# The first layer's last two tiles of a hybrid transformer taken one after the other instead of together

## The chip, the cores and the metric

The kernel runs on one core of one Trainium2 chip. The metric is the time of one execution in device microseconds (us). A core has a matrix engine (TensorE, PE in the profile; PEld is its weight load), VectorE (DVE), ScalarE (ACT), GpSimd (POOL), and SyncE (SP), which here only issues loads. Each has its own in-order stream of instructions, and they wait for each other on semaphores. Sixteen DMA engines move data between HBM and the on-chip memory.

## The reference, cut to what matters

Two layers over 256 latent tokens and 256 context tokens of width 1024, all in float32. Each layer mixes tokens and then applies a feed-forward part in which each token picks 128 single neurons (8 heads of 16) out of 16384:

```python
def peer_ffn(h, wq, keys, u, v):
    ...
    def one_chunk(xc):
        q = (xc @ wq).reshape(TOKEN_CHUNK, PEER_HEADS, 2, half)
        s = jnp.einsum('thpd,hpkd->thpk', q, keys).astype(jnp.float32)
        s_top, i_top = lax.top_k(s, PEER_TOPK)
        ...
        best_s, best_j = lax.top_k(cand_s, PEER_TOPK)
        idx = jnp.take_along_axis(cand_i, best_j, axis=-1)
        gate = jax.nn.softmax(best_s, axis=-1)
        act = jax.nn.gelu(jnp.einsum('thkd,td->thk', u[idx], xc).astype(jnp.float32), approximate=False)
        return jnp.einsum('thk,thkd->td', (gate * act).astype(v.dtype), v[idx])
```

Ahead of it stand a modulated RMSNorm, an input projection to three groups of heads (a gated long convolution called hyena, windowed attention with 8 query heads, differential attention with 4 heads), one output projection, and a gated residual. Latent tokens attend to latent and context tokens, context tokens only to context. The second layer needs the context only as keys and values, so only latent tokens go through its output projection and feed-forward part. The output is the latent stream after a last RMSNorm.

## The kernel before, in words

Tokens are in four tiles of 128: tiles 0 and 1 (`LAT`) are latent, 2 and 3 (`CTX`) context. `QUEUE` (L63) gives the order in which tiles go through the feed-forward part: (layer 0, tile 2), (0, 0), (0, 1), (0, 3), (1, 0), (1, 1). Each such turn is 128 *items* (`TILE_ITEMS`), one for each head and rank. For an item POOL gathers one row of `peer_u` per token (L1457) into one of 6 rooms of `rows`, VectorE takes its dot product with the token's normed activations in `area_y` (L1873), ScalarE applies gelu to four at a time and makes a 128x64 matrix `diag` of the weights (L1374, L1389), POOL gathers the row of `peer_v` (L1468) into one of 6 other rooms, and TensorE multiplies it with `diag` into an accumulator (L1214). A turn so moves 256 gathers of 128 rows of 4 KB.

All engines step through the same ticks. At tick i the `peer_u` gather of item i is issued, the dot of item i-4 is taken, the `peer_v` gather of item i-8 is issued, and item i-12 is multiplied (`DOT_AT` to `ADD_AT`, L50). The items come in two segments, four turns and two turns, with `between()` in the middle.

Everything else is cut into *units*, tuples such as `("q", l, ts, h, a)`, half a head's query projection for the tiles `ts`. Each unit has a due tick, written out by hand in `first_segment()` (L318) and `second_segment()`: `timed(start, (units, first, last), ...)` spreads units over ticks by the table `COST`. After each tick an engine runs the units that are due (`through`; VectorE a tick late, ScalarE and POOL two). The order of all units, `ORDER`, is the order of the plain weight loads too: `LOADS` lists each slab of 1 MB once per use by a key (`weight_key`), and SP loads the slab three further on into the ring of three when the last user of a slab is done (L810). A slab of kind "out" or "q" holds all 1024 rows of 256 columns; one of kind "rows" holds 256 rows of all 1024 columns.

Work for a turn is done in the turns before it. Attention of a tile (`attention_units`: scores s, transposes pt, products pv, ends tw, t1, t2), its output projection, its norm (m1, m2, m3), transposes (h2) and its first head (q, sc, and tk, the top-k in six parts on VectorE) stand in the turn before the tile's own; heads 1 to 7 come in the tile's own turn, one per 16 items (`later_heads`). POOL's gathers of a head wait for the last part of that head's top-k, which writes `t_gate` (L1537).

Most tiles are taken alone: `row_units` loads three broadcast rows of modulation values from `mod_scr` into `m_row`, which lies over `room_m`, all at once; `mix_units` projects with "rows" slabs (`wk`, L1155); `finish_units` norms. Tiles 1 and 3 of layer 0 are taken together: in turn 1 both have their attention, then `out_units(0, (1, 3))` projects both with "out" slabs (`wo`, L1168), 256 columns each. It needs gate1, a2 and b2 once for latent and once for context tokens, six rows in three buffers, so four are loaded when a buffer is free; in m3 VectorE (L1848, L1851) waits for a2 and b2 of each tile. In turn 2, heads 1 to 7 are computed for both tiles at once, so turn 3 has none.

Turn 0 has the latent projections, the hyena and the attention of tile 0 beside it, turn 2 the norm and the keys and values of context tile 2 for layer 1 (`kv_units(1, (2,))`, items 14 to 26), turn 3 the projections, hyena and attention of tile 0 for layer 1, and turn 4 attention, projection and first head of tile 1 for layer 1.

Rooms that other data leaves free for a time take gathered rows too: `spec` gives two more for `peer_u` rows in the items of `SPEC_U`, and the context half of `qT` one more for `peer_v` rows in the items of `QUERY_V` (L68), once tile 3's last scores are made (the wait at L1466). `rotation` gives each item the room that was used longest ago.

The change also touches `top_k` (L1494, L1502), which looks up by tile where its scores lie, and SP's wait before the keys of layer 1 (`ldk`, L847).

## Time and profile before

| | us |
|---|---|
| median of 3 runs | 2746.98 |
| lowest, highest | 2739.51, 2750.27 |
| the profiled execution, its own time | 2766.64 |
| its span, first to last instruction | 2764.6 |

| engine | busy us | share of the span |
|---|---|---|
| TensorE | 2090.3 | 76% |
| VectorE | 1785.2 | 65% |
| ScalarE | 727.7 | 26% |
| GpSimd | 1735.1 | 63% |
| DMA queue of the gathers (q0), packets' share of 16 engines | | 81.3% |
| DMA queue of the plain loads (q1) | | 12.9% |

The mean granted clock of TensorE is 0.793 of full speed. 974.76 MB are read from HBM, 353 GB/s over the span. The busy share of an engine says how much work it has, not whether it sets the pace; the share and the rate of the DMA engines, stretch by stretch, must be read beside it. One turn of 128 items takes 376 to 410 us (turn 3 apart, whose end runs into `between()`).

### The profile page before, as it was taken

The page shows a single profiled execution, that of the slowest core. Times are in us where ns is not written, and L with a number is a line of the kernel's source. Part 1 is how long each engine was busy: PE and PEld are TensorE (multiplying, and loading weights), DVE is VectorE, ACT ScalarE, POOL GpSimd, SP SyncE. Part 2 cuts the span into 40 slices and gives each one's busy share as a digit, 9 for nine tenths or more (in the row PEclk, how much of TensorE's full clock was granted, in tenths as well). Part 3 has the DMA queues.
Part 4 walks back from the last instruction along what each step waited for, and adds up shares of the span by engine and source line. Part 5 has one row for each costly group of instructions (what it writes and reads, how often), then busy time and mean ns, then how long its engine had stood idle before and what let it go on. Part 6 is the DMA issues. An engine that isn't in the chain of part 4 may idle for free.

```text
span 2764.6 us, 33401 instructions
## 1 busy us (share of the span) xinstructions
PE 2090.3 (76%) x10889; PEld 935.4 (34%) x10889; DVE 1785.2 (65%) x4251; ACT 727.7 (26%) x1842; POOL 1735.1 (63%) x1611
## 2 busy tenths in 40 slices
PE   6997788877887866776755887978687677667665
PEld 3555454323333432332211453334433222222221
DVE  5233787866877667888874466543676767666663
ACT  1111213523544122322221211432242212211121
POOL 1001766767677767777777766771377677677775
PEclk8999888887878976776776998689689677676666
DMA  9755999999999999999999999999699999999997
GB/s 319 266 212 183 386 389 345 376 372 386 377 351 353 399 365 362 383 388 387 370 373 373 376 397 359 345 349 375 215 348 379 401 374 383 386 388 380 352 354 295
DMA packets 322000, 979.41 MB, mean 354 GB/s; under 512 B 29192, under 2 KB 109114, under 8 KB 315302
## 3 DMA queue, kind: packets, MB, share of 16 engines
q0 software_dynamic: 228096, 855.74, 81.3%
q1 hardware_dynamic: 93734, 121.55, 12.9%
q8 instruction: 89, 1.46, 0.2%
q14 instruction: 81, 0.66, 0.1%
HBM read 974.76 MB, written 2.42 MB: 353 GB/s over the span
## 4 chain that ended last, share of the span: by engine, by line
POOL 27%; PE 27%; issue 16%; DMA 15%; DVE 9%; another core or an unknown queue 4%; ACT 1%; SPq 0%; DVEq 0%; POOLq 0%; ACTq 0%
POOL t_rows L1468 12%; POOL t_rows L1457 10%; PE bank L1214 9%; DMA t_rows<-peer_v,t_idx 8%; PE bank L999 4%; PE bank L1183 3%; POOL t_spec L1457 3%; POOL t_qT L1468 2%; DVE t_rows L1873 2%; DMA t_room_m<-mod_scr 2%; PE bank L1155 2%; PE bank L966 2%; PE bank L919 1%; PE bank L1070 1%
## 5 line engine op out<-in xcount | busy, mean ns | idle before, releaser
L1214 PE MATMUL bank<-t_rows,t_diag 64*64 64x512 f32 x5480 | 980.3, 773 | 391.8 <-DMA t_rows<-peer_v,t_idx 228.7
L1468 POOL DMA_INDIRECT t_rows<-peer_v,t_idx x685 | 772.0, 1127 | 333.0 <-issue 170.6
L1873 DVE SCALAR_TENSOR_TENSOR t_rows<-t_rows,t_area_y 128x1024 f32<-128x1024 f32 x600 | 737.1, 1229 | 301.6 <-DMA t_rows<-peer_u,t_idx 241.4
L1457 POOL DMA_INDIRECT t_rows<-peer_u,t_idx x600 | 642.9, 1071 | 312.9 <-issue 206.6
L1389 ACT ACTIVATE t_diag<-t_ident,t_wgt 128x64 f32<-128x64 f32 x768 | 251.8, 342 | 1074.4 <-remote 385.4
L1214 PEld LDWEIGHTS bank<-t_rows,t_diag 64*64 64x64 f32 x5480 | 199.2, 158 | 935.6 <-DMA t_rows<-peer_v,t_idx 486.5
L1873 DVE SCALAR_TENSOR_TENSOR t_spec<-t_spec,t_area_y 128x1024 f32<-128x1024 f32 x168 | 206.5, 1229 | 81.5 <-DMA t_spec<-peer_u,t_idx 68.0
L1183 PE MATMUL bank<-t_h2T,t_ring 128*128 128x128 f32 (+1 forms) x1280 | 225.6, 335 | 18.2 <-issue 17.2
L1183 PEld LDWEIGHTS bank<-t_h2T,t_ring 128*128 128x128 f32 x1280 | 196.3, 221 | 99.8 <-issue 91.4
L1457 POOL DMA_INDIRECT t_spec<-peer_u,t_idx x168 | 183.1, 1090 | 51.2 <-issue 51.2
L999 PE MATMUL bank<-t_hT,t_ring 128*128 128x256 f32 (+1 forms) x816 | 186.9, 385 | 15.5 <-ACT t_hT L1270 7.1
L1214 PE MATMUL bank<-t_qT,t_diag 64*64 64x512 f32 x664 | 132.9, 824 | 57.6 <-DMA t_qT<-peer_v,t_idx 37.9
L999 PEld LDWEIGHTS bank<-t_hT,t_ring 128*128 128x128 f32 x816 | 151.9, 199 | 68.0 <-issue 32.8
L1402 POOL DMA_DIRECT2D t_rows<-w_mod x48 | 25.9, 541 | 208.7 <-PE bank L966 175.0
L1690 DVE TENSOR_REDUCE t_mx<-bank 128x1 f32<-128x512 f32 (+2 forms) x96 | 55.7, 580 | 116.0 <-PE bank L1070 41.3
L1070 PE MATMUL bank<-t_kT,t_qT 64*128 64x512 f32 (+5 forms) x192 | 103.1, 629 | 12.5 <-ACT t_room_m L1313 8.8
L1468 POOL DMA_INDIRECT t_qT<-peer_v,t_idx x83 | 91.5, 1102 | 32.1 <-issue 21.3
L1374 ACT ACT_TABLE_LOAD x83 | 106.5, 1283 | 1.5
L1374 ACT ACTIVATE t_gel<-t_dots 128x4 f32<-128x4 f32 x192 | 38.9, 202 | 254.5 <-DVE t_rows L1873 130.3
L1128 PEld LDWEIGHTS bank<-t_v_sb,t_room_m 128*128 128x128 f32 x480 | 69.5, 218 | 69.9 <-issue 43.7
L1155 PE MATMUL bank<-t_ring,t_hT 128*128 128x512 f32 x128 | 69.4, 693 | 28.0 <-ACT t_hT L1346 13.5
L1128 PE MATMUL bank<-t_v_sb,t_room_m 128*128 128x64 f32 x480 | 78.2, 307 | 14.8 <-ACT t_room_m L1341 8.1
(284 smaller groups left out, 1985.6 us busy)
## 6 DMA issues: line engine op xcount, KB each, us to landing
t_rows<-w_mod POOLq DMA_DIRECT2D x48, 1024.0 KB, 7.7
t_ring<-peer_wq SPq DMA_DIRECT2D x40, 1024.0 KB
t_ring<-w_in SPq DMA_DIRECT2D x33, 1024.0 KB
t_ring<-w_out SPq DMA_DIRECT2D x20, 1024.0 KB
t_rows<-peer_v,t_idx POOLq DMA_INDIRECT x685
t_rows<-peer_u,t_idx POOLq DMA_INDIRECT x600
t_room_m<-mod_scr SPq DMA_DIRECT2D x18, 512.0 KB
t_spec<-peer_u,t_idx POOLq DMA_INDIRECT x168
```

The source lines that it names most:

```text
L999: last = nc.tensor.matmul(ps[:, 0:T * P], w[:, kk, c:c + P], hT[:, kk, 0:T * P], start=kk == 0, stop=kk == KD - 1)
L1070: last = nc.tensor.matmul(ps[:, 0:width], qT[part, t // 2, b, (t % 2) * P:(t % 2 + 1) * P], kT[part, kb, keys], start=True, stop=not masked)
L1128: last = nc.tensor.matmul(ob[:, o * 64:(o + 1) * 64], pT_buf[:, pt_slot(l, t, n) % 2, k * P:(k + 1) * P], v_sb[:, c, col:col + 64], start= ...
L1155: last = nc.tensor.matmul(mix_bank(l, t, half)[:, :], hT[:, 2 * j + kk, 0:P], w[:, kk, half * 512:(half + 1) * 512], start=j == 1 and kk = ...
L1183: last = nc.tensor.matmul(ps[:, 0:W], w[:, kk, a * P:(a + 1) * P], h2T[:, kk, 0:W], start=kk == 0, stop=kk == KD - 1)
L1214: last = nc.tensor.matmul(sum_bank[r][64 * c:64 * c + 64, :], diag[tok, n % DIAGS, :], v_rows[row][tok, c * 512:(c + 1) * 512], start=k == ...
L1374: nc.scalar.activation(gel[:, b, :], dots[:, b, :], ACT.Gelu).then_inc(gelu_done, 1)
L1389: nc.scalar.activation(diag[:, n % DIAGS, :], ident2[:, :], ACT.Copy, scale=wgt[:, n // BATCH % 4, n % BATCH:n % BATCH + 1]).then_inc(diag ...
L1457: pool.indirect_dma_start(u_rows[row], None, A["peer_u"], bass.IndirectOffsetOnAxis(idx[:, t, h, j:j + 1], 0)) \
L1468: pool.indirect_dma_start(v_rows[row], None, A["peer_v"], bass.IndirectOffsetOnAxis(idx[:, t, h, j:j + 1], 0)) \
L1690: done(V.tensor_reduce(mx[:, n:n + 1], at(u)[:, 0:width], AX, ALU.max))
L1873: done(V.scalar_tensor_tensor(out=u_rows[row], in0=u_rows[row], scalar=1.0, in1=area_y[:, t, :], op0=ALU.mult, op1=ALU.mult, accum_out=dot ...
```

## The change

Tiles 1 and 3 of layer 0 are taken apart. Tile 1 has its attention, projection (`mix_units`), norm and first head in turn 1; tile 3 the same in turn 2, a tile's time later. Heads 1 to 7 of tile 1 stay in turn 2 but for one tile, those of tile 3 move to turn 3. The norm, keys and values of context tile 2 for layer 1, which overwrite what tile 3's attention reads, move back in turn 2, from items 2 to 26 to items 62 to 88. The seventh room for `peer_v` rows opens at item 288 (turn 2, item 32) and no longer at item 190 (turn 1, item 62).

```diff
--- before.py
+++ after.py
@@ -65,7 +65,7 @@
 
 
 SPEC_U = [(58, 3 * TILE_ITEMS + 36), (3 * TILE_ITEMS + 86, 6 * TILE_ITEMS)]
-QUERY_V = [(TILE_ITEMS + 62, 6 * TILE_ITEMS)]
+QUERY_V = [(2 * TILE_ITEMS + 32, 6 * TILE_ITEMS)]
 
 
 def rotation(rows, extra):
@@ -317,7 +317,7 @@
 
 def first_segment():
     T = TILE_ITEMS
-    out = later_heads(0, (2,)) + later_heads(1, (0,)) + later_heads(2, (1, 3))
+    out = later_heads(0, (2,)) + later_heads(1, (0,)) + later_heads(2, (1,)) + later_heads(3, (3,))
     hy, at, hd = hyena_units(0, LAT), attention_units(0, 0), head_units(0, (0,), 0)
     mix, fin = sum(mix_units(0, 0), []), finish_units(0, 0)
     out += timed(0, ([u for u in qkv_units(0, LAT) if u != ("V", 0, LAT, 1)], 4, 26), (hy[0:6], 26.5, 38.5),
@@ -326,16 +326,21 @@
                  (row_units(0, (0,)), 95.1, 95.1), (at[-1:], 95, 95), (mix, 96.5, 106.5), (fin[0:1], 107.5, 107.5),
                  (fin[1:2], 109.5, 109.5), (fin[2:3], 111.5, 111.5), (fin[3:], 113.5, 114), (hd[0:2], 116, 118),
                  (hd[2:3], 120, 120), (hd[3:], 122.1, 126))
-    a1, a3, o, hd = attention_units(0, 1), attention_units(0, 3), out_units(0, (1, 3)), head_units(0, (1, 3), 0)
-    out += timed(T, (a1[:-2], 1, 38), (a1[-2:-1], 38.5, 38.5), (a1[-1:], 41, 41), (a3[:-2], 41, 66),
-                 (a3[-2:-1], 66.5, 66.5), (a3[-1:], 69, 69), (o[0:3], 69.1, 69.1), (o[3:9], 70.5, 73), (o[9:17], 75.5, 91),
-                 (o[17:19], 91.5, 91.5), (o[19:21], 92, 92.5), (o[21:23], 94.5, 95), (o[23:26], 96.5, 99.5),
-                 (o[26:], 101, 103), (hd[0:2], 105.5, 108.5), (hd[2:3], 111, 111), (hd[3:], 113.2, 125))
+    at, hd = attention_units(0, 1), head_units(0, (1,), 0)
+    mix, fin = sum(mix_units(0, 1), []), finish_units(0, 1)
+    out += timed(T, (at[:-2], 1, 46), (at[-2:-1], 46.5, 46.5), (at[-1:], 49, 49), (row_units(0, (1,)), 49.1, 49.1),
+                 (mix, 52, 66), (fin[0:1], 67, 67), (fin[1:2], 69.5, 69.5), (fin[2:3], 72, 72),
+                 (fin[3:], 100, 101), (hd[0:2], 104, 106), (hd[2:3], 109, 109), (hd[3:], 111.5, 122))
+    at, hd = attention_units(0, 3), head_units(0, (3,), 0)
+    mix, fin = sum(mix_units(0, 3), []), finish_units(0, 3)
+    out += timed(2 * T, (at[:-2], 1, 34), (at[-2:-1], 34.5, 34.5), (at[-1:], 37, 37), (row_units(0, (3,)), 37.1, 37.1),
+                 (mix, 40, 54), (fin[0:1], 55, 55), (fin[1:2], 57.5, 57.5), (fin[2:3], 60, 60),
+                 (fin[3:], 100, 101), (hd[0:2], 104, 106), (hd[2:3], 109, 109), (hd[3:], 111.5, 122))
     out += [(q * T + ADD_AT + 1.5, ("ldg", q)) for q in range(1, 4) if new_gate5(q)]
     out += [(3 * T + 44, ("ldc",))]
     n2, n0 = norm_units(1, (2,)), norm_units(1, LAT)
-    out += timed(2 * T, (n2[0:1], 2, 2), (n2[1:2], 5, 5), (n2[2:3], 8, 8), (n2[3:], 10, 11), (kv_units(1, (2,)), 14, 26),
-                 (n0[0:1], 30, 30), (n0[2:3], 33, 33), (n0[4:5], 36, 36))
+    out += timed(2 * T, (n0[0:1], 30, 30), (n0[2:3], 33, 33), (n0[4:5], 36, 36), (n2[0:1], 62, 62), (n2[1:2], 65, 65),
+                 (n2[2:3], 68, 68), (n2[3:], 70, 71), (kv_units(1, (2,)), 74, 88))
     hy, at = hyena_units(1, LAT), attention_units(1, 0)
     out += timed(3 * T, (n0[1:2], 16, 16), (n0[3:4], 18.5, 18.5), (n0[5:6], 20.5, 20.5), (n0[6:], 22.5, 24.5),
                  (qkv_units(1, LAT), 26, 50), (hy[0:6], 50.5, 62), (hy[6:12], 62.5, 65), (hy[12:14], 67.5, 69.5),
@@ -844,7 +849,7 @@
                     wait_taken(sp, u)
                     sp.dma_start(spec_scr[:, k, :], spec_stage[k % 2]).then_inc(spec_out[k % 2], 16)
                 elif kind == "ldk":
-                    wait_group(sp, ("sp", 1, 4) if u[1] == 0 else ("sc", 0, (1, 3), HEADS - 1))
+                    wait_group(sp, ("sp", 1, 4) if u[1] == 0 else ("sc", 0, (3,), HEADS - 1))
                     sp.dma_start(keysT[:, :, :], A["keysT"][u[1]]).then_inc(keys_in, 16)
                 elif kind == "gl" and MODS_BETWEEN:
                     sp.wait_ge(v_used, SEGMENTS[0][1])
@@ -1491,7 +1496,7 @@
 
             def top_k(u):
                 _, l, t, h, part = u
-                k = [ts for ts in ((2,), (0,), (1, 3), (1,)) if ("sc", l, ts, h) in POSITION and t in ts][0].index(t)
+                k = [ts for ts in ((2,), (0,), (1,), (3,)) if ("sc", l, ts, h) in POSITION and t in ts][0].index(t)
                 cand, cand2 = cands[:, 0:256], cands[:, 256:512]
                 c3 = cand.rearrange("p (a b) -> p a b", a=TOPK)
                 oh3 = cands[:, :].rearrange("p (s r) -> p s r", r=TOPK)
@@ -1499,7 +1504,7 @@
                 if part in (0, 1):
                     a = part
                     src = sc_buf[:, (2 * k + a) * P:(2 * k + a + 1) * P]
-                    ts = [ts for ts in ((2,), (0,), (1, 3), (1,)) if ("sc", l, ts, h) in POSITION and t in ts][0]
+                    ts = [ts for ts in ((2,), (0,), (1,), (3,)) if ("sc", l, ts, h) in POSITION and t in ts][0]
                     if a == 0:
                         wait_taken(dve, ("sc", l, ts, h))
                     done(V.max(top_s[:, a, 0:8], src))
```

## Rows read from the trace of the kernel before

**Rows 1.** The page: first line, bytes moved, loads by size (KB of one).
```profile
span 2764.6 us, 33401 instructions
...
DMA packets 322000, 979.41 MB, mean 354 GB/s; under 512 B 29192, under 2 KB 109114, under 8 KB 315302
...
t_ring<-peer_wq SPq DMA_DIRECT2D x40, 1024.0 KB
...
t_ring<-w_out SPq DMA_DIRECT2D x20, 1024.0 KB
...
t_room_m<-mod_scr SPq DMA_DIRECT2D x18, 512.0 KB
```

**Rows 2.** Windows, turns 0 to 5: us, busy (x) by engine, PEclk, DMA share, GB/s.
```profile
303.50:615.40 311.90, 259.33 (x1456) 131.53 (x1448) 238.22 (x565) 95.44 (x237) 211.42 (x193) 0.88 0.99 373
715.80:1076.90 361.10, 274.91 (x1573) 125.17 (x1565) 273.74 (x678) 120.43 (x302) 256.29 (x228) 0.82 0.98 368
1124.40:1458.90 334.50, 236.21 (x1248) 89.10 (x1244) 275.48 (x730) 88.79 (x222) 249.12 (x225) 0.74 1.00 379
1504.40:1809.90 305.50, 255.60 (x1313) 122.34 (x1313) 166.50 (x316) 76.48 (x198) 214.84 (x193) 0.85 0.98 371
2011.80:2358.60 346.80, 257.63 (x1304) 97.69 (x1302) 235.00 (x562) 92.69 (x235) 249.86 (x226) 0.75 0.99 377
2404.70:2734.00 329.30, 223.05 (x1112) 71.69 (x1112) 206.26 (x481) 64.38 (x187) 238.27 (x225) 0.67 0.98 367
```

**Rows 3.** Windows, pieces of 16 items in turns 1 and 2.
```profile
666.80:715.80 49.00, 42.15 (x212) 19.35 (x208) 35.03 (x84) 25.61 (x52) 34.02 (x32) 0.80 0.96 361
...
971.70:1028.40 56.70, 38.73 (x228) 19.65 (x224) 35.70 (x80) 13.44 (x39) 35.59 (x34) 0.78 0.96 357
1076.90:1124.40 47.50, 29.63 (x148) 12.41 (x148) 29.62 (x83) 14.59 (x36) 35.88 (x33) 0.68 0.99 383
...
1172.70:1221.80 49.10, 35.12 (x176) 12.08 (x168) 38.59 (x106) 14.19 (x33) 37.66 (x33) 0.67 1.03 402
```

**Rows 4.** Windows, pieces of 16 items in turns 3 and 5.
```profile
1600.50:1653.80 53.30, 46.37 (x260) 27.49 (x253) 30.52 (x58) 6.39 (x22) 36.85 (x32) 1.00 1.04 397
...
2453.40:2499.50 46.10, 30.85 (x164) 9.54 (x164) 30.29 (x74) 7.43 (x22) 35.90 (x32) 0.72 1.02 396
...
2642.30:2688.40 46.10, 33.72 (x160) 12.32 (x156) 29.74 (x74) 8.86 (x26) 32.80 (x32) 0.71 0.98 361
```

**Rows 5.** Waits of DVE in turn 1: us in total, times, longest.
```profile
DVE t_area_y L1851 <- DMA t_room_m<-mod_scr: 18.7, 2, 12.3
```

**Rows 6.** Timeline in turn 1: start us, us, engine, line, tiles [idle before].
```profile
988.08 0.37 SPq L878 DMA_DIRECT2D t_room_m<-mod_scr  x1
...
1004.08 1.23 DVE L1851 TENSOR_TENSOR t_area_y<-t_area_y,t_room_m 128x1024 f32<-128x1024 f32 x1 [12.35 <-DMA t_room_m<-mod_scr]
...
1006.84 0.94 POOL L1457 DMA_INDIRECT t_rows<-peer_u,t_idx  x1 [9.32 <-DVE t_rows L1873]
```

**Rows 7.** Waits of POOL, turn 1 to item 189 (six rooms).
```profile
POOL t_rows L1468 <- remote: 13.0, 9, 2.3
POOL t_rows L1468 <- PE bank L1214: 6.5, 9, 2.3
POOL t_rows L1457 <- DVE t_gate L1537: 6.3, 2, 4.3
```

**Rows 8.** Waits of POOL, turn 1 from item 190 (seven rooms).
```profile
POOL t_rows L1457 <- DVE t_gate L1537: 11.1, 3, 5.7
...
POOL t_rows L1468 <- remote: 4.5, 3, 1.8
```

**Rows 9.** Waits of POOL, turn 4.
```profile
POOL t_rows L1457 <- DVE t_gate L1537: 8.8, 2, 5.6
```

**Rows 10.** Groups by form: recorded matmuls, busy us, mean ns of one.
```profile
L1183 PE MATMUL bank<-t_h2T,t_ring 128*128 128x128 f32 x1024 | 158.3, 315 | 14.3 <-issue 13.4 <-ACT t_h2T L1352 0.9
...
L1183 PE MATMUL bank<-t_h2T,t_ring 128*128 128x256 f32 x256 | 67.3, 416 | 3.9 <-issue 3.8
```

## The prediction

> **What bounds the kernel now.** I first read the page: one core, a span of 2764.6 us, and weight loads of 1024 KB beside the gathers [rows 1]. The gathers are the bulk. An item needs one row of `peer_u` and one of `peer_v` per token, 128 rows of 4 KB each, so 1.05 MB; 768 items are 805 MB of the 979 MB that the page counts [rows 1].
>
> Then I cut the span into turns of 128 items, the order of tiles in `QUEUE`: turn 0 is tile 2, turn 1 tile 0, turn 2 tile 1, turn 3 tile 3 (all layer 0), turns 4 and 5 the two tiles of layer 1. The edges are the starts of the L1457 gathers, counted. Items 16 to 127 of each turn (16 to 111 for turns 0 and 3) are free of start and end effects [rows 2]. Look at the last two columns: the DMA share is 0.98 to 1.00 in every one, and the rate only moves between 367 and 379 GB/s. No engine is near that: VectorE, the highest, is busy 275.48 of 334.5 us in turn 2. So **the DMA engines bound the middle of the kernel**, and a stretch is about as long as its bytes divided by 0.37 to 0.38 MB/us. Turn 1 is the longest at 361.1 us; turn 4, whose work beside the experts is one tile's attention, output projection and first head, takes 346.8, and turn 2, which has only heads and two small projections beside it, 334.5.
>
> Pieces of 16 items show the two regimes. With over 3 MB of plain loads in a piece the rate is 392 to 402 GB/s [rows 3, 4]; with gathers alone a piece still takes 46.1 us at 361 GB/s, and a neighbour with 1.6 MB more took the same 46.1 us at 396 [rows 4]. So a head's load is free in a light piece and is paid at about 397 GB/s in a dense one.
>
> Last I looked at what makes turn 1 long beyond its bytes. In the piece from 971.7 us (56.7 us at 357 GB/s, [rows 3]) VectorE stands in m3 for rows of `mod_scr` for 18.7 us in two waits [rows 5]. The last of these rows is issued at 988.08, when m3 of the first tile has freed its buffer; VectorE resumes at 1004.08, 16 us later, and the dots queued behind it stop, so POOL issues nothing for 9.32 us [rows 6]. This is a real hole in the gather stream. POOL also waits for the next head's expert numbers (the write of `t_gate`) 6.3 and 11.1 us in the two parts of turn 1, against 8.8 in turn 4 [rows 7, 8, 9].
>
> **The change, part by part.**
>
> *Loads.* The joint version reads each slab of `w_out` and `peer_wq` once for both tiles. Apart, `w_out` is read again (4 slabs) and `peer_wq` again (8): 12 slabs of 1024 KB [rows 1], 12.58 MB or 1.3% of all bytes. Broadcast rows are 3 + 3 as against 6, 512 KB each, so no more. By turn, slabs counted in the schedule: turn 1 had 7 heads of tile 0, 4 of `w_out` and a first head, 12, and keeps 12, but its rows fall from 6 to 3 (-1.6 MB). Turn 2 had 7 heads and 3 slabs for the layer-1 keys and values; it gets 4 of `w_out` and a first head more, and 3 rows: +6.8 MB. Turn 3 had 9 slabs of `w_in` and no heads; it gets 7 heads: +7.3 MB.
>
> *Turn 1.* After the change its schedule is that of turn 4 nearly line by line (attention to item 46 or 40, `wk` from 52 or 45, norm after it, first head from 104), with the same bytes. The late row loads go: `row_units` asks for all three rows at item 49, over 20 items before m3 needs the last. I take turn 4's own length: 361.1 to 346.8, **-14 us** [rows 2]. The first 16 items stay at 49.0 us [rows 3].
>
> *The seventh room for `peer_v` rows* opens at item 288 in place of 190, since the query half it lies in is needed by tile 3 for a turn longer: 98 items run with six rooms. In the first part of turn 1 (six rooms, 62 items) POOL waited 6.5 us for TensorE and 13.0 us for a releaser that the profile calls remote, at the `peer_v` gather; in the second part (seven rooms, 66 items) 4.5 us remote, and no row on TensorE [rows 7, 8]. If all the difference were time it would be 15 us in 62 items, 24 us in 98. The lower end is zero: the DMA engines are full in both parts. I take **+2 us**, near zero, because the dense attention pieces with six rooms (49.0 us, [rows 3]) are no longer than the mean piece of turn 4 (346.8 / 7 = 49.5 us, [rows 2]).
>
> *Turn 2* gets tile 3's attention, output projection and first head. Turn 4 is again the model: 334.5 to 346.8, +12.3. Turn 4 lacks the 3 slabs of layer-1 keys and values that turn 2 keeps, moved from items 14 to 26 to items 74 to 88: 3.1 MB at 397 GB/s is 8 us, half of which I count as free because those items are light, +4. Context attention is over 256 keys, not 512, -2. The first piece, 47.5 us, becomes one with attention, 49.0, +1.5 [rows 3]. Together **+16 us**. The ends: 0, if the missing 6.8 MB fit under the ceiling (334.5 us at 397 GB/s carry 132.8 MB, 6.0 more than now), and 18, all of it at 379 GB/s.
>
> *Turn 3* gets seven heads. In its three dense pieces (the one shown at 397 GB/s, [rows 4], and its neighbours at 392 and 380) I count 2.65 us for each of three 1.05 MB slabs, in the four others 0.5 to 1 us as the light pieces of turn 5 show. **+11 us.** The ends are 0 and 7.3 MB at 371 GB/s, 20 us. A check: turn 0 has the same mix (projections, hyena, attention, heads) plus an output projection and takes 311.9 us against 305.5 for the same 96 items, so the upper half of this range needs a reason of its own.
>
> *TensorE, VectorE, queues.* A head's projection for two tiles is 256 recorded matmuls of 256 columns, 67.3 us busy; apart it is 512 of 128, by 158.3/1024 each 79 us [rows 10]: 12 us more over two turns in which TensorE has 60 to 100 us idle. Top-k parts are as many as before, but are spread over two turns, and turn 2's VectorE, the busiest, loses half of them to turn 3, the emptiest (166.50 us of 305.5). SP issues 12 more loads in order, each behind the same wait on its slab's last user; its queue is never what a load waits for, the slab is. The new wait of POOL at item 288 is for the last score group of tile 3, issued by item 33 of turn 2, while the `peer_v` gather for item 288 is issued at tick 40: 7 ticks or some 20 us of cover; were it late, both gather streams would stand behind it.
>
> **Sum:** -14 + 2 + 16 + 11 = +15 us on the profiled execution's 2766.6, so 2781.6. The runs have a median of 2746.98, 0.993 of that; the same ratio gives **2762 us**, +0.54%. About 0.5% (13.7 us) is what a measurement of this kernel can tell from no change, so my forecast lies on the edge of it.
>
> **Rivals.**
>
> *Every byte is paid.* For it: the share column never leaves 0.98 to 1.00 in whole turns [rows 2]. Against it: the light pieces [rows 4]. Turn 2 +18, turn 3 +20, turn 1 -14: +24 us, 2771; with the upper end of the rooms, +46. The Trainium skill, "DMA: Bandwidth & Descriptors", Specifications, puts the HBM limit of one core near 358 GB/s, by which every extra byte would be paid at that rate, 35 us for 12.6 MB. By that rule there would be no light pieces at all; the trace does not agree, a piece of 49.1 us ran at 402 GB/s [rows 3].
>
> *The gaps fill (ends faster).* More plain loads in flight raise the rate, as in pieces at 392 to 402 GB/s. If turns 1 to 3 all ran at 397, turn 2 would carry its load in 336.5 us (+2), turn 3 with no change (its 113.3 MB + 6.3 are under 121.3), and turn 1, 131.3 MB, in 331 (-30): -28 us, 2719. It decides from a mean rate of some 390 GB/s in turns 1 and 2. Against it: turn 4 has just this mix and runs at 377 [rows 2].
>
> *Late expert numbers.* With one tile's top-k behind another tile's attention, turns 2 and 3 get the wait for `t_gate` that turn 1 has (17.4 us in all, [rows 7, 8]) and turn 2 and 3 lack. In turn 3 VectorE also stands in the hyena steps. One turn at turn 1's price adds 17 to the forecast: +32 us, 2779.
>
> *The change does little:* light pieces of turns 2 and 3 take up nearly everything but the attention's own stalls, +3 us, 2750.
>
> **Chances.** Forecast (+8 to +22) 0.45, of it 0.23 over the bound and 0.22 under; every byte 0.17; late numbers 0.08; little 0.17; gaps fill 0.13. So slower 0.48, same 0.39, faster 0.13. The range for 8 in 10 goes from -11 us (part of the way to the filled gaps) to +41 (every byte and most of the room's upper end): 2736 to 2788. The likeliest case's own range is 2755 to 2769.
>
> **What the changed profile should show.** No wait of m3 for `mod_scr` and no 9 us hole at POOL in turn 1, items 16 to 127 of it near 347 us; the same items of turn 2 near 349 at about 377 GB/s; turn 3's pieces 1 to 3 us longer each, its rate above 371; bytes up by 12.6 MB. I am wrong if turn 2 or 3 keeps its length (the gaps fill), if POOL waits for `t_gate` over 10 us in turn 2 or 3 (late numbers), or if the `peer_v` gather waits on TensorE over 15 us in items 190 to 288 (rooms).

## The result and the profile after

The changed kernel takes 2776.2 us (median of 4 runs, 2764.5 to 2783.5) against 2746.0: a ratio of 1.0106, interval 1.0073 to 1.0139. In a second set of runs on another chip, with the experiments below, it is 2785.3 against 2764.6, a ratio of 1.0077 (1.0049 to 1.0106). So the change costs 21 to 30 us between medians. The forecast was +15 us, within a range that reached to +41. The two profiled executions that are compared below lie 17.0 us apart (spans of 2764.6 and 2781.6 us), so an account by turns explains 17 us; the profiled execution of the second set took 2777.9 us, 7 under its set's median.

The page of the changed kernel, where it answers to [rows 1]:

```profile
span 2781.6 us, 33844 instructions
...
DMA packets 328338, 992.03 MB, mean 357 GB/s; under 512 B 29384, under 2 KB 113402, under 8 KB 321638
...
t_ring<-peer_wq SPq DMA_DIRECT2D x48, 1024.0 KB
...
t_ring<-w_out SPq DMA_DIRECT2D x24, 1024.0 KB
...
t_room_m<-mod_scr SPq DMA_DIRECT2D x18, 512.0 KB
```

The 12 slabs are there, 8 of `peer_wq` and 4 of `w_out`, and 12.6 MB more are moved. The line numbers of the changed file are 5 higher in the engines' code (the `peer_u` gather is L1462, the `peer_v` gather L1473, the dot L1878).

Windows of the same items as [rows 2], turns 0 to 5:

```profile
305.00:620.40 315.40, 257.91 (x1448) 132.65 (x1440) 237.16 (x565) 95.98 (x236) 212.81 (x194) 0.88 0.98 368
720.90:1065.70 344.80, 252.62 (x1360) 90.70 (x1356) 240.63 (x570) 98.82 (x242) 251.61 (x226) 0.76 1.00 383
1112.60:1454.80 342.20, 247.23 (x1338) 96.58 (x1337) 233.75 (x566) 92.71 (x247) 256.52 (x228) 0.78 1.02 391
1501.90:1830.90 329.00, 276.59 (x1514) 151.27 (x1518) 225.17 (x540) 94.05 (x238) 208.34 (x193) 0.88 0.97 364
2033.30:2377.10 343.80, 257.51 (x1315) 98.97 (x1314) 235.76 (x564) 92.28 (x235) 245.38 (x226) 0.75 0.99 379
2424.50:2751.00 326.50, 220.94 (x1128) 71.35 (x1128) 207.56 (x484) 64.76 (x188) 240.75 (x225) 0.72 0.99 374
```

Turn 1 fell by 16.3 us, to 344.8. Turn 2 rose by 7.7. Turn 3's 96 items rose by 23.5, to 329.0. Turn 0, in which nothing was changed, is 3.5 us longer, turns 4 and 5 are 3 us shorter each; that is how well one execution repeats another. VectorE's column shows what was moved: 273.7 to 240.6 us in turn 1, 275.5 to 233.8 in turn 2, 166.5 to 225.2 in turn 3.

The table counts the starts of the `peer_u` gathers in each trace, in us. Turn 3 runs to the first gather of turn 4, so it contains `between()`; what lies behind its item 111 takes 162 to 169 us in all of them. "32-47" and "48-63" are two pieces of 16 items of turn 3.

```
                 turn 1  turn 2  turn 3 |  32-47  48-63
before            410.2   382.0   515.9 |   48.3   53.3
after             392.8   389.1   542.9 |   55.4   69.3
after, 2nd set    391.1   390.4   535.1 |   57.4   62.6
e1_rooms          409.8   383.8   515.4 |   49.9   51.9
e7_m3             406.6   383.6   510.7 |   50.2   51.7
e2_ldc            391.5   389.2   538.1 |   57.1   59.1
e3_heads          394.9   390.3   547.7 |   48.8   73.9
e4_both           391.9   388.8   544.6 |   51.4   76.0
e5_bytes3         392.4   391.7   531.6 |   57.6   57.7
e6_bytes          391.8   390.9   532.2 |   55.2   57.6
f2_q              390.6   389.0   533.4 |   55.6   59.4
f3_tk             393.5   391.5   518.4 |   53.6   56.1
f1_clear          392.4   395.3   520.5 |   50.8   52.5
f4_half           401.9   384.8   513.2 |   50.2   51.2
```

Turn 1 gained 17 to 19 us, turn 2 lost 7 to 8, turn 3 lost 19 to 27. Nearly all of turn 3's loss is in items 32 to 63, where the projections of layer 1 and its hyena stand. There the kernel before has these waits of VectorE and POOL (us in total, times, longest):

```profile
DVE t_room_m L1647 <- remote: 27.0, 4, 12.4
DVE t_room_m L1655 <- PE bank L999: 7.3, 4, 1.9
DVE t_rows L1873 <- DMA t_rows<-peer_u,t_idx: 5.3, 6, 1.4
```

```profile
POOL t_rows L1457 <- DVE t_rows L1873: 6.6, 4, 1.8
```

and the changed kernel these, of VectorE, POOL and TensorE:

```profile
DVE t_room_m L1660 <- PE bank L1004: 16.1, 3, 13.1
DVE t_room_m L1652 <- PE bank L1025: 14.6, 3, 8.7
DVE t_room_m L1652 <- remote: 9.8, 1, 9.8
DVE t_room_m L1652 <- issue: 3.7, 1, 3.7
```

```profile
POOL t_rows L1462 <- DVE t_rows L1878: 33.8, 9, 12.9
```

```profile
PE bank L1004 <- DMA t_ring<-w_in: 11.7, 1, 11.7
```

VectorE's lines are the rotation of queries and keys (L1647, after L1652) and the hyena's short convolution (L1655, after L1660). Before, it still waits 5.3 us for gathered rows; after, it never does: the rows are there, VectorE is late, and POOL stands 33.8 us for a dot that would free a room, against 6.6. TensorE stood once, 11.7 us, for a slab of `w_in`; in the profile of the second set this wait is 3.2 us and the piece takes 62.6 us instead of 69.3, so the length of this wait is a matter of the single execution.

The windows of items 32 to 63, before and after:

```profile
1552.20:1653.80 101.60, 94.67 (x534) 56.73 (x533) 57.38 (x110) 14.55 (x49) 71.29 (x64) 1.00 1.03 395
```

```profile
1550.60:1675.30 124.70, 108.07 (x640) 68.72 (x640) 78.14 (x186) 23.20 (x64) 68.09 (x64) 0.95 1.00 376
```

VectorE is busy 57.38 of 101.6 us before and 78.14 of 124.7 after: 20.8 us of work were put into its in-order stream. Its waits are 45.3 us before and 44.2 after. That busy time and waits together make up the window says nothing, since the view lists all idle time and the sum does so for every engine. What tells is what the waits are for. Before, 5.3 us are for gathered rows and 34.3 stand at the rotation and the convolution, which by the kernel wait for results of TensorE (7.3 are put down to TensorE, 27.0 to a releaser called remote). After, none are for gathered rows, and POOL waits for VectorE. POOL's wait for VectorE is the measure of it, and over all runs the length of these 32 items goes roughly with it (us; the last column counts the wait for the expert numbers of the head that item 64 begins):

```
                 items 32-63   for dots  for numbers
f4_half                101.4        8.0
before                 101.6        6.6
e1_rooms               101.8        5.8
e7_m3                  101.9        8.2
f1_clear               103.3        6.7
f3_tk                  109.6       12.6
e6_bytes               112.8       22.6
f2_q                   114.9       23.1
e5_bytes3              115.3       25.1
e2_ldc                 116.1       26.4
after, 2nd set         120.0       26.7
e3_heads               122.7       14.3         12.3
after                  124.7       33.8
e4_both                127.4       20.3         12.3
```

### The profile page after: what moved, and what is told of

Its sections match the earlier page's. It is cut to its first block, busy times and chain, and to the rows that moved or that the text cites. A ratio compares the mean times of both kernels' runs of the same rounds, so it can differ in the third digit from the quotient of the medians.

```text
span 2781.6 us, 33844 instructions
## 1 busy us (share of the span) xinstructions
PE 2110.4 (76%) x11081; PEld 945.3 (34%) x11081; DVE 1783.6 (64%) x4243; ACT 740.3 (27%) x1870; POOL 1734.9 (62%) x1611
## 4 chain that ended last, share of the span: by engine, by line
PE 33%; POOL 24%; issue 15%; DMA 15%; DVE 10%; another core or an unknown queue 2%; ACT 1%; SPq 1%; DVEq 0%; POOLq 0%; ACTq 0%
PE bank L1219 11%; POOL t_rows L1473 11%; POOL t_rows L1462 9%; DMA t_rows<-peer_v,t_idx 8%; PE bank L1004 5%; PE bank L1188 3%; POOL t_spec L1462 3%; PE bank L1160 3%; DMA t_ring<-w_in 2%; PE bank L924 2%; PE bank L971 2%; DMA t_rows<-peer_u,t_idx 2%; PE bank L1075 2%; DVE t_rows L1878 2%
## 5 line engine op out<-in xcount | busy, mean ns | idle before, releaser
L1219 PE MATMUL bank<-t_rows,t_diag 64*64 64x512 f32 x5592 | 1006.1, 773 | 405.2 <-DMA t_rows<-peer_v,t_idx 255.8
L1473 POOL DMA_INDIRECT t_rows<-peer_v,t_idx x699 | 783.6, 1121 | 330.7 <-issue 176.4
L1878 DVE SCALAR_TENSOR_TENSOR t_rows<-t_rows,t_area_y 128x1024 f32<-128x1024 f32 x600 | 737.4, 1229 | 333.4 <-DMA t_rows<-peer_u,t_idx 245.6
L1462 POOL DMA_INDIRECT t_rows<-peer_u,t_idx x600 | 641.0, 1068 | 326.7 <-issue 204.5
L1878 DVE SCALAR_TENSOR_TENSOR t_spec<-t_spec,t_area_y 128x1024 f32<-128x1024 f32 x168 | 206.1, 1227 | 112.4 <-DMA t_spec<-peer_u,t_idx 82.4
L1188 PE MATMUL bank<-t_h2T,t_ring 128*128 128x128 f32 x1536 | 238.2, 313 | 28.1 <-issue 27.0
L1188 PEld LDWEIGHTS bank<-t_h2T,t_ring 128*128 128x128 f32 x1536 | 215.0, 221 | 114.7 <-issue 111.8
L1462 POOL DMA_INDIRECT t_spec<-peer_u,t_idx x168 | 184.7, 1099 | 51.1 <-issue 50.4
L1160 PE MATMUL bank<-t_ring,t_hT 128*128 128x512 f32 x192 | 106.4, 706 | 23.3 <-ACT t_hT L1351 14.9
L1219 PE MATMUL bank<-t_qT,t_diag 64*64 64x512 f32 x552 | 100.7, 779 | 27.8 <-DMA t_qT<-peer_v,t_idx 19.9
L1473 POOL DMA_INDIRECT t_qT<-peer_v,t_idx x69 | 79.2, 1148 | 32.2 <-issue 16.4
L1133 PEld LDWEIGHTS bank<-t_v_sb,t_room_m 128*128 128x128 f32 x480 | 73.9, 229 | 73.5 <-issue 54.0
```

The costliest lines, as they stand in the source:

```text
L1133: last = nc.tensor.matmul(ob[:, o * 64:(o + 1) * 64], pT_buf[:, pt_slot(l, t, n) % 2, k * P:(k + 1) * P], v_sb[:, c, col:col + 64], start= ...
L1160: last = nc.tensor.matmul(mix_bank(l, t, half)[:, :], hT[:, 2 * j + kk, 0:P], w[:, kk, half * 512:(half + 1) * 512], start=j == 1 and kk = ...
L1188: last = nc.tensor.matmul(ps[:, 0:W], w[:, kk, a * P:(a + 1) * P], h2T[:, kk, 0:W], start=kk == 0, stop=kk == KD - 1)
L1219: last = nc.tensor.matmul(sum_bank[r][64 * c:64 * c + 64, :], diag[tok, n % DIAGS, :], v_rows[row][tok, c * 512:(c + 1) * 512], start=k == ...
L1462: pool.indirect_dma_start(u_rows[row], None, A["peer_u"], bass.IndirectOffsetOnAxis(idx[:, t, h, j:j + 1], 0)) \
L1473: pool.indirect_dma_start(v_rows[row], None, A["peer_v"], bass.IndirectOffsetOnAxis(idx[:, t, h, j:j + 1], 0)) \
```

## The experiments

All ratios are to the kernel before on the same chip, with 95% intervals. The times in the expectations start from a kernel before of 2747 us; on the chips of these runs it takes 2764 to 2767, so ratios and differences are what compares.

**The room alone.** `e1_rooms` makes only this edit to the kernel before:

```diff
-QUERY_V = [(TILE_ITEMS + 62, 6 * TILE_ITEMS)]
+QUERY_V = [(2 * TILE_ITEMS + 32, 6 * TILE_ITEMS)]
```

> The kernel before with one part of the change alone: the seventh room for peer_v rows opens at item 288 instead of 190. Theory A (the loss comes from turn 3's dense pieces, items 32 to 63) and theory B (every added byte is paid) both expect no more than +2 us, a ratio of 0.999 to 1.001. Theory C (the missing room costs the 15 us of waits that POOL had more in 62 items) expects +10 to +24 us, all of it in items 190 to 288, a ratio of 1.004 to 1.009.

Measured: 1.0012 (0.9992 to 1.0032); turns 1 and 2 together 793.6 us against 792.2. The waits of POOL in items 190 to 287, first of the kernel before, then of this one:

```profile
POOL t_rows L1468 <- PE bank L1214: 6.2, 6, 2.2
POOL t_rows L1468 <- remote: 5.8, 4, 1.8
```

```profile
POOL t_rows L1468 <- PE bank L1214: 14.8, 15, 4.2
...
POOL t_rows L1468 <- remote: 7.3, 4, 2.4
```

POOL waits 10 us more at the `peer_v` gather, and the time doesn't show it. Theory C falls; the interval leaves room for 9 us, the turns for 2.

**The changed kernel again**, as a base for those beside it.

> The changed kernel again, as the reference for the runs beside it. All theories expect 2765 to 2783 us, 1.007 to 1.014 of the kernel before.

Measured: 1.0077 (1.0049 to 1.0106).

**The bytes.** `e5_bytes3` and `e6_bytes` leave units, waits and issues as they are and cut loads:

```diff
+                if kind == "q" and ts == (3,) and c > 0:       # e6: also c == 0
+                    sp.dma_start(wslot(LOADS[n])[:, 0:1, :], A["peer_wq"][l].rearrange("(k p) c -> p k c", p=P)
+                                 [:, 0:1, c * W_COLS:(c + 1) * W_COLS]).then_inc(w_in_slot[n % W_SLOTS], 16)
+                    return
...
+                if kind == "rows" and ts == (3,):              # e6 alone
+                    sp.dma_start(wslot(LOADS[n])[:, :, 0:128], A["w_out"][l, 2 * c * P:(2 * c + 2) * P, 0:128]
+                                 .rearrange("(k p) c -> p k c", p=P)).then_inc(w_in_slot[n % W_SLOTS], 16)
+                    return
```

> The changed kernel, with the slabs of peer_wq for tile 3's heads 1 to 7 loaded to one eighth (one of eight blocks of 128 rows; the rest of the slab is what lay there), so the heads of turn 3 are computed from other weights and the output is another. 6.4 MB fall away, every unit, wait and issue stays. Theory A: turn 3's items 32 to 63 fall from 125 us to 102 to 108, the sum by 20 to 28 us, to 2748 to 2756. Theory B: 6.4 MB at 0.375 MB/us are 17 us, spread over all seven pieces at 2 to 3 us each, 2759. If it is the slots of the ring and the order of the loads and not their bytes, under 6 us, 2770 or more.

> As the run before, and tile 3's first head slab to one eighth and its four w_out slabs (256 rows of 1024 columns) to 128 columns as well, so tile 3's projection and heads are computed from other weights. 11.0 MB of the 12.6 added are gone, so nearly the bytes of the kernel before with the schedule of the changed one. Theory A: as the run before and 3 to 7 us less from turn 2, in all 2742 to 2752. Theory B: 29 us less than the changed kernel, 2747, of which 12 in turn 2. If the schedule alone costs (attention and top-k behind one another), it stays above 2760.

Measured: 1.0049 (1.0031 to 1.0066) and 1.0054 (1.0033 to 1.0076). Without 6.4 MB the kernel is 8 us faster than the changed one of the same set, without 11.0 MB also 8, and the intervals overlap that of the changed kernel. The rival that every byte is paid wanted 17 and 29; theory A wanted 20 to 28 for the first and missed as well. In items 32 to 63 of turn 3, `e5_bytes3` takes 115.3 us against 120.0 in the second set, so some of the bytes may be paid there. Turn 2 is the plainest case. These are the windows of its items 16 to 127, of the changed kernel in the second set and of `e6_bytes`:

```profile
1110.60:1451.20 340.60, 248.62 (x1354) 94.38 (x1352) 236.69 (x568) 93.44 (x249) 253.40 (x228) 0.76 1.02 392
```

```profile
1113.20:1453.50 340.30, 254.72 (x1363) 97.93 (x1362) 237.86 (x570) 93.29 (x250) 252.89 (x228) 0.76 1.00 376
```

The rate falls from 392 to 376 GB/s, the DMA share from 1.02 to 1.00, and the length is the same within 0.3 us. A DMA share near 1.00 had been my ground for calling the DMA engines the bound.

**The bytes of the gathers.** `f4_half` takes the kernel before and halves what each `peer_v` gather moves:

```diff
-                    pool.indirect_dma_start(v_rows[row], None, A["peer_v"],
+                    pool.indirect_dma_start(v_rows[row][:, 0:512], None, A["peer_v"].rearrange("r (h c) -> (r h) c", h=2),
```

> The kernel before, with each gather of peer_v taking 512 columns and not 1024 (from a view of half rows), so the output is another. 201 of 979 MB fall away, the number of gathers stays. If the DMA engines' bytes bound turns 1, 2, 4 and 5, as the prediction says, these shorten to some 0.78 of their length, until POOL, at two issues of 0.94 us and two gaps of 0.3 us, bounds an item at 2.5 us: turn 5 from 374 to 320 to 330 us, the sum to 2450 to 2520. If the pace of an item is set by the round through POOL, VectorE, ScalarE and TensorE, turn 5 stays above 350 us and the sum above 2620.

Measured: 0.9926 (0.99 to 0.9952). 201 MB less, a fifth of all bytes, and the kernel is 0.7% faster, so the second case of the expectation holds. Turns 1 and 4 are 8.3 us shorter each, turn 2 is 2.8 longer, and turn 5, the lightest, takes 374.7 us against 373.6. Its items 16 to 127:

```profile
2384.00:2711.00 327.00, 215.31 (x1112) 70.39 (x1104) 202.78 (x476) 65.89 (x188) 251.29 (x223) 0.69 0.85 278
```

POOL's groups in the same items, of this run (busy us, mean ns of one, and the idle time before it by releaser) and of the kernel before:

```profile
L1457 POOL DMA_INDIRECT t_rows<-peer_u,t_idx x84 | 102.6, 1222 | 25.6 <-issue 25.6
L1468 POOL DMA_INDIRECT t_rows<-peer_v,t_idx x95 | 100.6, 1059 | 35.2 <-issue 25.7 <-remote 8.0 <-PE bank L1214 1.5
```

```profile
L1468 POOL DMA_INDIRECT t_rows<-peer_v,t_idx x95 | 104.6, 1101 | 49.1 <-issue 21.6 <-remote 17.4 <-PE bank L1214 10.1
L1457 POOL DMA_INDIRECT t_rows<-peer_u,t_idx x84 | 86.3, 1027 | 27.2 <-issue 27.2
```

POOL is busy 251.29 us, and before nearly each gather it stands 0.3 us that the view calls issue, 25.6 and 25.7 us in the two groups shown, 63 with the two others: 315 of 327.0. In the kernel before POOL was at it for 238.27 + 61 = 300 of 329.3 us in [rows 2], and its waits for TensorE and a remote releaser were 29 us. Halving the `peer_v` bytes took these waits to 12 us, and POOL's own time grew by 13. A half-size gather takes POOL hardly less time: 1059 ns against 1101 in the mean of the group, a median of 965 against 952 over the whole trace; the `peer_u` gathers, which were not cut, took 1222 against 1027. So bytes do not set the pace of the light turns, and POOL's issuing, 96% of the stretch, is the nearest reading of what does. It is not shown: no run changes the number of gathers, on which POOL's time and the count of DMA packets both depend.

POOL's time per gather is not fixed either. In the kernel before, the 808 gathers that start while no dot (L1873) runs on VectorE take 0.96 us in the mean, 2 of them over 1.4 us; the 728 that start during a dot take 1.26 us, 238 of them over 1.4. So part of POOL's busy time goes with VectorE's dots beside it.

**The order of loads.** `e2_ldc`:

```diff
-    out += [(3 * T + 44, ("ldc",))]
+    out += [(3 * T + 51, ("ldc",))]
```

> The changed kernel with one load moved in SP's order: the hyena spectrum (1280 KB) of layer 1 is asked for at item 51 of turn 3 instead of 44, behind the slabs of w_in and not between them. Theory A' (the slab of w_in that TensorE stood 11.7 us for was late because SP was held 8.8 us in the issue of the spectrum and its bytes ran beside the slab's): items 48 to 63 of turn 3 shorten by 8 to 15 us, to 2761 to 2768. Theory A'' (there are too many slabs in too few items, whatever their order): under 4 us, 2772 to 2777. Theory B (bytes): none. A hyena step that then waits for the spectrum would show as a wait of VectorE on t_spec and up to 8 us more.

Measured: 1.0045 (1.0017 to 1.0074). Piece 48-63 is 59.1 us, 10.2 shorter than in the first profile of the changed kernel, as A' said, but 3.5 shorter than in the second, as A'' said. The interval overlaps that of the changed kernel, so a gain is not shown.

**Three heads moved.** `e3_heads` moves tile 3's heads 2, 3 and 4 in turn 3, `e4_both` adds the edit above:

```diff
-        out += timed(q * TILE_ITEMS + (h - 1) * TOPK, *parts)
+        start = {2: 8, 3: 16, 4: 51}.get(h, (h - 1) * TOPK) if q == 3 else (h - 1) * TOPK
+        out += timed(q * TILE_ITEMS + start, *parts)
```

> The changed kernel with tile 3's heads 2, 3 and 4 at items 8, 16 and 51 of turn 3 in place of 16, 32 and 48, so that from item 26 to 50, where the nine slabs of w_in go, no slab of peer_wq is in between. All bytes and units stay. Theory A: items 32 to 63 fall from 125 us by 8 to 18, items 0 to 31 grow by 2 to 5, in all 2760 to 2770. Theory B: no change, 2774 to 2778.

> Both edits of the two runs before. Theory A: turn 3 comes to 8 to 15 us of its length before the change, 2755 to 2766. Theory B: none, 2774 to 2778.

Measured: 1.0094 (1.0063 to 1.0125) and 1.0109 (1.0073 to 1.0146). Both missed, but the pieces tell something: 32-47, which lost its head, is back at 48.8 us, the length before the change, and 48-63 is at 73.9. There head 4's top-k stands three items later, among the convolutions, and its numbers come late: in both runs POOL waits 12.3 us for `t_gate` before the `peer_u` gather of item 64, where the changed kernel waits for none. So the placing of head 4 spoiled both, and they don't decide between the theories. Which part of a head costs the rest, the next three runs ask.

**A ladder.** `f2_q` is `e5_bytes3` with one of eight matmuls in the projections of tile 3's heads 1 to 7; `f3_tk` is `f2_q` without their top-k:

```diff
 # f2_q
-                    for kk in range(KD):
+                    n_kk = 1 if ts == (3,) and h > 0 else KD
+                    for kk in range(n_kk):
 # f3_tk, in top_k; part 5 then writes the numbers and gates alone
+                if t == 3 and h > 0:
+                    if part == 0:
+                        wait_taken(dve, ("sc", l, (3,), h))
+                    if part < 5:
+                        done(V.tensor_scalar(pick[:, 1, 0:1], pick[:, 1, 0:1], 1.0, None, ALU.mult),
+                             {1: sc_read, 2: best_ready}.get(part, dve_c))
+                        return
```

> The changed kernel with the slabs of tile 3's heads 1 to 7 loaded to one eighth, as in the run before that cut them, and one of eight matmuls in their projections, so these heads are computed from other queries and the output is another. Theory D: most of what turn 3 lost comes back with TensorE's part: from 532 us with the slabs cut alone to 518 to 524, items 32 to 63 from 115 to 103 to 108. If top-k on VectorE is the cost: 528 to 532.

> As the run before, and of the top-k of these seven heads only the writes of the numbers and gates stay, the rest is one short operation for each part, so all seven heads gather the rows of head 0, and the output is another. Nothing of the moved heads is left in turn 3 but their score matmul and their units. Theory D: no more than 4 us less than the run before, turn 3 at 514 to 520, as in the kernel before. If VectorE's top-k is the cost: 10 to 16 us less than the run before.

Measured: 1.0045 (1.0029 to 1.0061) and 0.9985 (0.9966 to 1.0003). Taking seven of eight projection matmuls out does nothing (turn 3: 531.6, 533.4 us). Taking top-k out as well brings 15 us in turn 3 and 0.6% in all, with intervals apart. Theory D missed in both. It had rested on rows like these, items 32 to 47 of the changed kernel and of `f2_q`:

```profile
1550.60:1606.10 55.50, 55.50 (x332) 34.66 (x333) 36.10 (x88) 13.56 (x36) 32.80 (x32) 1.00 1.03 389
```

```profile
1548.00:1603.50 55.50, 55.50 (x305) 33.48 (x305) 36.04 (x88) 14.30 (x37) 32.48 (x32) 0.95 1.04 396
...
1548.00:1662.90 114.90, 107.18 (x585) 65.43 (x584) 78.16 (x186) 24.20 (x65) 66.71 (x64) 0.93 1.00 377
```

The first two show TensorE busy in every microsecond, 55.50 of 55.50, and in the second of these one head's matmuls are cut from 32 recorded ones to 4. But the granted clock is 0.95 there and 1.00 in the first, and over items 32 to 63 TensorE's busy time is 107.20 us in `e5_bytes3` and 107.18 in `f2_q`, with the clock at 0.96 and 0.93. What the cut matmuls freed (8.4 to 1.7 us) the projections of layer 1 took up, in `e5_bytes3` and `f2_q`:

```profile
L1008 PE MATMUL bank<-t_hT,t_ring 128*128 128x256 f32 x192 | 44.6, 386 | 1.5 <-DMA t_ring<-w_in 1.5
```

```profile
L1008 PE MATMUL bank<-t_hT,t_ring 128*128 128x256 f32 x208 | 53.5, 415 | 4.5 <-DMA t_ring<-w_in 4.5
```

So `f2_q` shows that fewer matmuls of the heads don't shorten the turn, and not what a TensorE with less busy time would do. The third row of the windows is items 32 to 63 of `f2_q`; here are the same items of `f3_tk`:

```profile
1549.40:1659.00 109.60, 102.18 (x568) 63.02 (x567) 60.08 (x126) 22.47 (x64) 66.96 (x64) 0.95 1.03 393
```

VectorE's busy time falls by 18.1 us and the length of these 32 items by 5.3; the rest of the 15 us lies in the other pieces of the turn, 1 to 3 us each. So of the 13.3 us that `f2_q` takes more than the kernel before in these items, top-k accounts for 5.3, and 10 of its 15 us come from the other pieces, in which `f2_q` had lost 6. POOL's wait for dots falls from 23.1 to 12.6 us. Of the 8 us left over 101.6, 4.9 stand beside the projections of layer 1: 205 recorded matmuls with 412 ns in the mean (granted clock 0.95) against 204 with 385 (1.00). Whether they are the reason was not tried. Two things weaken the step: all seven heads gather the same rows in `f3_tk`, and top-k was not taken out alone, with TensorE's work in place.

**The heads out of the way.** `f1_clear` is the changed kernel with this in `later_heads`, and tile 3's head 0 some 3 to 10 items earlier:

```diff
+        start = {1: -16, 2: -8, 3: 0, 4: 8, 5: 16, 6: 66, 7: 82}[h] if q == 3 else (h - 1) * TOPK
```

> The changed kernel with tile 3's heads moved so that none falls in items 26 to 64 of turn 3: heads 1 to 7 at items -16, -8, 0, 8, 16, 66 and 82 (negative: in turn 2), head 0 a little earlier. All units and bytes stay. Theory D (in items 26 to 64 of turn 3 TensorE is full, so every head's 5 us of matmuls there lengthen the kernel by as much, in other places they don't): turn 3 comes back from 535 to 543 us to 518 to 526, turn 2 grows by 0 to 4, in all 10 to 20 us less than the changed kernel, 0.997 to 1.003 of the kernel before. Theory B (bytes): no change, 1.007 to 1.011. If VectorE's top-k is what costs wherever it stands, it also stays above 1.005.

Measured: 1.0026 (1.0005 to 1.0047). Turn 3 is 520.5 us, 15 to 22 less, turn 2 rose by 5 to 6. Items 32 to 63, and POOL's wait for dots in them:

```profile
1551.80:1655.10 103.30, 97.70 (x545) 58.78 (x544) 59.13 (x115) 16.88 (x52) 67.83 (x64) 0.97 1.03 395
```

```profile
POOL t_rows L1463 <- DVE t_rows L1879: 6.7, 3, 4.5
```

All bytes, all matmuls and all of top-k are still in the kernel, in other items; 103.3 us and a wait of 6.7 us are nearly what the kernel before has (101.6 and 6.6). The expected times came true but for turn 2. The move relieved both engines: in items 32 to 63 VectorE is busy 59.13 us against 78.15 in the second set, TensorE 97.70 against 113.09. This run shows that the heads in these items are the cause; that it is their top-k more than their matmuls rests on `f2_q` and `f3_tk`. `f3_tk` has nearly the same VectorE work there (60.08 us), more on TensorE (102.18), and takes 6.3 us longer, so TensorE's part is not nothing.

**The late row loads.** `e7_m3` takes the stall in m3 away from the kernel before; the transposes and the first head's projection come a little later with it:

```diff
-(o[23:26], 96.5, 99.5),
-                 (o[26:], 101, 103), (hd[0:2], 105.5, 108.5), (hd[2:3], 111, 111), (hd[3:], 113.2, 125))
+(o[23:25], 97.5, 97.5),
+                 (o[25:26], 104.5, 104.5), (o[26:], 105.5, 106.5), (hd[0:2], 107, 109), (hd[2:3], 111, 111), (hd[3:], 113.2, 125))
```

> The kernel before with tile 3's m3, the step in which VectorE stood 12.3 us for the last row of mod_scr, at item 104.5 of turn 1 instead of 99, the transposes behind it at 105.5. This takes away the stall alone, without the split and its bytes. If the hole of 9.3 us in the gather stream is what the split gained in items 80 to 111 (17.6 us), most of it comes back here: items 80 to 111 shorter by 8 to 14 us, 2733 to 2739. If those items were long for their bytes (5.6 MB of plain loads in the piece) only, under 3 us, 2743 to 2747.

Measured: 1.0022 (0.9998 to 1.0046), so no gain. Waits of VectorE and of POOL in its turn 1, for comparison with [rows 5] and [rows 7, 8]:

```profile
DVE t_mx L1690 <- PE bank L1070: 17.7, 7, 6.5
DVE t_rows L1873 <- DMA t_rows<-peer_u,t_idx: 9.8, 5, 2.9
```

```profile
POOL t_rows L1468 <- PE bank L1214: 18.0, 15, 2.8
POOL t_rows L1457 <- DVE t_gate L1537: 15.2, 3, 7.7
POOL t_rows L1468 <- remote: 12.3, 7, 2.5
```

The waits for `mod_scr` and the hole of 9.3 us are gone. Turn 1 is 406.6 us, 3.6 less, as much as one execution differs from another. POOL waits 18.0 us for TensorE at the `peer_v` gather, where the same view of the kernel before has 8.5: the 9.3 us of the hole are waited elsewhere. So the hole, the most striking row of turn 1, was not what made it long.

## Why the prediction was right or wrong

The sign and the range held, and so did the signs of the terms; the bound that I named did not, and the total came near by luck. In the first pair of profiles turns 1 to 3 sum to -17.4 + 7.1 + 27.0 = +16.7 us, against the forecast's +15, because turn 2 came out 9 us below its term and turn 3 16 us above.

- **The bound.** "The DMA engines bound the middle of the kernel" is the step that failed. I took a DMA share of 0.98 to 1.00 for saturation and read "no engine is near that" from busy columns that leave out POOL's 0.3 us before each gather: with it POOL is at 300 of 329.3 us in turn 5. Nor is VectorE "the highest": TensorE is busy 255.60 of 305.5 us in turn 3 [rows 2], a larger share than VectorE's 275.48 of 334.5. `e6_bytes` (4.6 MB less in turn 2, the same length) and `f4_half` refute the bound for turns 2 and 5. Turns 1 and 4 lost 8.3 us each of over 380 with a fifth of all bytes, so bytes count there, but little.
- **Turn 1, -14 us.** Measured -17 to -19. Taking turn 4's length as the model was good. The reason beside it, the row loads' stall, was wrong (`e7_m3`). What is left is that a tile's attention and projection went out of the turn, 33 us of VectorE's work and 22 us of TensorE's recorded work; that this is the cause was not tried by itself and stays open.
- **The room, +2 us.** Measured +1.4 in the turns concerned. The 15 us of waits behind the upper end were 13: in the seven-room part POOL also waits 2.0 us for TensorE, a row below the ones I had read. My sign for a miss, POOL waiting over 15 us for TensorE at the `peer_v` gather in items 190 to 288, was nearly met (14.0 us in the changed kernel, 14.8 in `e1_rooms`), and still the time doesn't show the room.
- **Turn 2, +16 us.** Measured +7 to +8. Turn 4 was a good model again: items 16 to 127 of the two now take 342.2 and 343.8 us in one execution. What was too large is turn 4's own length in the execution before (346.8), the 4 us for three slabs, which cost nothing, and the 1.5 us of the first piece.
- **Turn 3, +11 us.** Measured +19 to +27, and this term was mis-sized for lack of a term. I priced seven slabs by bytes, and noted top-k only as work that went to "the emptiest" turn, VectorE being busy 166.50 of 305.5 us, so it stood in the sum at nothing. A mean over the turn hid that in items 32 to 63 VectorE's stream already waited mostly for TensorE and hardly for gathered rows, so that more work in it makes the dots late. The bytes were priced about right: 2.65 us for a slab in a dense piece, two heads' slabs cut to an eighth, are 4.6 us, and `e5_bytes3` is 4.7 shorter in items 32 to 63 than the second set. Over the turn, the slabs' bytes are 3 to 11 us (535.1 and 542.9 to 531.6, two executions of the base), top-k 15 (`f3_tk`, with what weakens it), the heads' matmuls nothing that `f2_q` could show. What the heads cost in items 32 to 63 beyond bytes and top-k, 8 us, stays open.
- **Rivals.** "Every byte is paid" had nearly the right total, +24, and is refuted by `e6_bytes`: a coincidence of sums. "The gaps fill" did not happen, though turn 2's rate rose to 391 GB/s: rate was not what limited it. Late expert numbers did not come; POOL's wait for `t_gate` is not among the rows of turn 2 and is 1.4 us in items 0 to 111 of turn 3. Their price showed in `e3_heads` and `e4_both`, 12.3 us. The range held because the errors came to +6 to +15 us in sum. Of the chances, slower (0.48) came true.
- **Signs.** Turn 1's items 16 to 127 at 344.8 us (347 said), no wait of m3 in it and no hole, bytes up by 12.6 MB: right. Turn 2's at 342.2 us and 391 GB/s (349 at 377 said): wrong. Turn 3's pieces 1 to 3 us longer each and its rate above 371: wrong, two pieces are 7 and 16 us longer, the five others change by less than 2, and the rate is 364.

## What to carry to other kernels

A DMA share of 1.00 with a rate that moves between stretches is no proof that bytes are the bound: cut the bytes of one stream and see whether the stretch shortens. Before work is moved into a stretch, look piece by piece at what each in-order engine there waits for. An engine that waits for the stream it serves (here VectorE for gathered rows) has room; one that waits for other engines while work queues behind it has little, however low its busy share over the stage. And a visible hole in the critical chain is worth only what the engines can't make up behind it.

## What the runs showed of the hardware that I had not expected

The mean DMA share fell only to 0.85 when turn 5 ran at 278 GB/s, against 0.98 at 367 in [rows 2], for nearly the same length: the share does not fall in step with the rate.

An indirect gather of 128 rows took POOL as long to issue with 2 KB rows as with 4 KB ones, a median of 0.965 us against 0.952, with 0.3 us before it. It took longer, 1.26 us in the mean against 0.96, when a dot was running on VectorE at its start. The Trainium skill, "DMA: Bandwidth & Descriptors", Specifications, gives about 358 GB/s as the HBM limit per core, and says under Bandwidth, Measured, that this is what each core gets when both cores of a pair stream. Stretches of 340 us ran at 390 to 392 here, where the kernel uses one core, so for it the figure is not a ceiling.

TensorE's recorded busy time was 55.50 of 55.50 us in a dense piece with 332 recorded matmuls at a granted clock of 1.00 and in the same piece with 305 at 0.95: a full bar does not say how much work there was.
